# More row buffers in the first layer's expert sums, and half-size weight slots for the second context mixer

## The diff under test

1. Layer 0's ring grows. From place 66 it has 8 buffers: the two new ones lie in weight slots 2 and 3. From place 102 it has 9, from 200 it has 10 and from 328 it has 11: the new ones lie on the scores of tiles 0, 1 and 2, whose experts have been chosen by then. Layer 1 keeps its 6 and then 12. A new buffer is used at the place at which it joins.
2. The weights of `mix(1, CTX)` and `context_queries(1)` use slots 0 and 1 only, each seen as two halves with a semaphore of its own. A whole fill takes two halves and waits for the later of the fills that held them; a half fill takes the half that was filled longest ago. For all other fills the four slots go round as before.
3. POOL's wait for the last latent scores at place 66 is now made in both layers.
4. `out_nat` is one buffer, laid on `xnat0`, in place of four on the scores.

```diff
-ROW_RING, ROW_RING_LATE = 6, 12
+ROW_RING, ROW_BUFFERS = 6, 15
 GROW = 66
+ROWS_IN_SLOTS, ROWS_IN_ZONE, ROWS_IN_SCORES = (6, 7, 8, 9), (10, 11), (12, 13, 14)
+NEW_ROWS = ({GROW: ROWS_IN_SLOTS[2:], 102: ROWS_IN_SCORES[0:1], 200: ROWS_IN_SCORES[1:2], 328: ROWS_IN_SCORES[2:3]},
+            {GROW: ROWS_IN_SLOTS + ROWS_IN_ZONE})
...
+WHOLE = ("mod", "qk", "v", "r", "query")
+def fill_places():
+    last, loads, places = 2 * SLOTS * [-1], 2 * SLOTS * [0], []
     for n, what in enumerate(FILLS):
...
+        late_context = what[0] != "mod" and what[1:3] == (1, CTX)
+        if what[0] in WHOLE:
+            covers, starts = 2, (0, 2) if late_context else (0, 2, 4, 6)
+        else:
+            covers, starts = 1, (0, 1, 2, 3) if late_context else (0, 2, 4, 6)
+        at = min(starts, key=lambda a: max(last[a:a + covers]))
+        before = max(last[at:at + covers])
+        last[at:at + covers] = covers * [n]
+        loads[at] += 16
+        places.append((at, loads[at], before))
+    return places
...
 def row_buffers():
...
+        ring = list(range(ROW_RING))
         for p in range(NT[LAT] * PICKS):
...
+            new = NEW_ROWS[l].get(p, ())
+            ring = list(new) + ring
+            b = ring.pop(0)
+            ring.append(b)
+            landed[b] += 16
+            used.append((b, landed[b], last[b]))
...
-    out_nat = [place(f"out_nat{t}", [P, D], at=[area[CTX].end + t * PH * 2 * P * 4]) for t in range(NT[LAT])]
+    out_nat = place("out_nat", [P, D], at=[e[0]])
     xnat0 = place("xnat0", [P, KC, P], at=e)
...
-                if f >= SLOTS:
-                    hold(sp, *released(FILLS[f - SLOTS]))
+                w, _, before = FILL_PLACE[f]
+                if before >= 0:
+                    hold(sp, *released(FILLS[before]))
...
-                    if l == DEPTH - 1 and p == GROW:
-                        hold(pool, s_sm, 2 * 2 * DEPTH * PH)
-                    if before is not None and p >= ROW_RING:
+                    if p == GROW:
+                        hold(pool, s_sm, 2 * (2 * l + 2) * PH)
+                    if before >= l * NT[LAT] * PICKS:
                         hold(pool, s_pv[LAT], before + 1)
```

More of the change, by code:

```diff
@@ L117 @@
 FILL = {what: n for n, what in enumerate(FILLS)}
-def fill_values():
-    loads, values = SLOTS * [0], []
+WHOLE = ("mod", "qk", "v", "r", "query")
+def fill_places():
+    last, loads, places = 2 * SLOTS * [-1], 2 * SLOTS * [0], []
     for n, what in enumerate(FILLS):
[L124 to L129, removed]
+        late_context = what[0] != "mod" and what[1:3] == (1, CTX)
[9 more added lines that the diff above has]
+    return places
+FILL_PLACE = fill_places()
 def constants():
@@ L245, in row_buffers @@
 def row_buffers():
-    used, per_buffer, last = [], ROW_RING_LATE * [0], ROW_RING_LATE * [None]
+    used, landed = [], ROW_BUFFERS * [0]
+    last = [-1] * ROW_BUFFERS
     for l in range(DEPTH):
+        ring = list(range(ROW_RING))
         for p in range(NT[LAT] * PICKS):
[L250 to L255, removed]
+            new = NEW_ROWS[l].get(p, ())
[4 more added lines that the diff above has]
+            used.append((b, landed[b], last[b]))
             last[b] = l * NT[LAT] * PICKS + p
     return used
-assert GROW % ROW_RING == 0
 ROWS = row_buffers()
@@ L370, in build @@
         slot.append(place(f"slot{i}", [P, KC, WCOLS], at=[at]))
-        raw8.append(place(f"wraw{i}", [P, KC, P], at=[at]))
-        raw4.append(place(f"fraw{i}", [P, GROUPS, P], at=[at]))
+        for half in range(2):
+            raw8.append(place(f"wraw{2 * i + half}", [P, KC, P], at=[at + half * SLOT // 2]))
+            raw4.append(place(f"fraw{2 * i + half}", [P, GROUPS, P], at=[at + half * SLOT // 2]))
     def mix_area(s):
@@ L468, in build @@
     assert q[0] <= area[CTX].end
-    out_nat = [place(f"out_nat{t}", [P, D], at=[area[CTX].end + t * PH * 2 * P * 4]) for t in range(NT[LAT])]
     peer[LAT].wts = place("wts_lat", [P, NT[LAT], PICKS], at=e)
     peer[LAT].idx = place("idx_lat", [P, NT[LAT], PICKS], U32, at=e)
+    out_nat = place("out_nat", [P, D], at=[e[0]])
     xnat0 = place("xnat0", [P, KC, P], at=e)
     rows = [place(f"rows{i}", [P, 2, D], at=e) for i in range(ROW_RING)]
-    rows += [place(f"rows{ROW_RING + i}", [P, 2, D], at=[slots_at + i * SLOT]) for i in range(SLOTS)]
-    rows += [place(f"rows{ROW_RING + SLOTS + i}", [P, 2, D], at=[zone + i * 8 * D]) for i in range(2)]
-    assert len(rows) == ROW_RING_LATE and zone + 16 * D <= zone + 19456
+    rows += [place(f"rows{ROWS_IN_SLOTS[i]}", [P, 2, D], at=[slots_at + i * SLOT]) for i in range(SLOTS)]
+    rows += [place(f"rows{ROWS_IN_ZONE[i]}", [P, 2, D], at=[zone + i * 8 * D]) for i in range(2)]
+    rows += [place(f"rows{ROWS_IN_SCORES[t]}", [P, 2, D], at=[area[CTX].end + t * PH * 2 * P * 4]) for t in range(3)]
+    assert len(rows) == ROW_BUFFERS and 16 * D <= 19456
     diag = [place(f"diag{i}", [P, GL, P], at=e) for i in range(2)]
@@ L519, in build @@
         s_const, s_tab, s_x, s_cols = sem("const_loaded"), sem("tables_loaded"), sem("x_loaded"), sem("columns_loaded")
-        s_slot = [sem(f"slot{i}_loaded") for i in range(SLOTS)]
+        s_slot = [sem(f"half_slot{i}_loaded") for i in range(2 * SLOTS)]
         s_wlr, s_wab, s_init, s_table = sem("wlr_loaded"), sem("wab_loaded"), sem("states_loaded"), sem("fourier_loaded")
@@ L524, in build @@
         s_gv = [sem(f"ctx_v_rows{i}_gathered") for i in range(V_RING)]
-        s_rows = [sem(f"lat_rows{i}_gathered") for i in range(ROW_RING_LATE)]
+        s_rows = [sem(f"lat_rows{i}_gathered") for i in range(ROW_BUFFERS)]
         s_new, s_y = sem("new_state_stored"), sem("y_stored")
@@ L616, in loaded @@
         def loaded(what):
-            f = FILL[what]
-            return s_slot[f % SLOTS], FILL_VALUE[f]
+            at, landed, _ = FILL_PLACE[FILL[what]]
+            return s_slot[at], landed
         def slot_of(what):
-            return FILL[what] % SLOTS
+            at = FILL_PLACE[FILL[what]][0]
+            return at // 2 if what[0] in WHOLE else at
         def released(what):
@@ L651, in _ @@
                     sp.dma_start(xT[:, :, COLS[LAT]], x_sample).then_inc(s_x, 16)
-                if f >= SLOTS:
-                    hold(sp, *released(FILLS[f - SLOTS]))
+                w, _, before = FILL_PLACE[f]
+                if before >= 0:
+                    hold(sp, *released(FILLS[before]))
                 kind, l = what[0], what[1]
-                w, full = f % SLOTS, slot[f % SLOTS]
+                full = slot[w // 2]
                 if kind == "mod":
@@ L1137, in latent_sums @@
                             need(pe, s_xu[s], 2 * tile_no(l, s, t - 1))
-                        turn_out(l, s, t - 1, half, out_nat[t - 1])
+                        turn_out(l, s, t - 1, half, out_nat)
                 for half in range(2):
@@ L1143, in latent_sums @@
                     pe.wait_ge(s_xu[s], 2 * tile_no(l, s, t) + half)
-                    turn_out(l, s, t, half, out_nat[t])
+                    turn_out(l, s, t, half, out_nat)
             def last_norm(s, at):
@@ L1396, in sums_copied @@
                     act.wait_ge(s_pv[s], (tile_no(l, s, t) + 1) * PICKS)
-                    af(out_nat[t][:, :], pair[1][:, :], ACT.Copy).then_inc(s_on2, 1)
+                    af(out_nat[:, :], pair[1][:, :], ACT.Copy).then_inc(s_on2, 1)
                 for n in range(groups):
```

## The program it belongs to

```python
qry = (x @ w_query).reshape(n, 8, 2, 128)
s = einsum('nhpd,hpkd->nhpk', qry, sub_keys)          # 2 x 128 key scores a head
...                                                   # top 16 of each, top 16 of their sums
idx = take_along_axis(cidx, sel, axis=-1)             # 8 heads x 16 experts a token
a = gelu(einsum('nd,nhkd->nhk', x, expert_u[idx]))
out = einsum('nhk,nhkd->nd', softmax(top_s) * a, expert_v[idx])
```

## Where the time went without the edit

| | |
|---|---|
| three runs | 4804.44, 4805.03, 4808.74 us; median 4805.03 |
| the profiled execution | 4810.45 us, span 4808.7 us |
| busy in the span | PE 81%, DVE 64%, POOL 37%, ACT 32% |
| moved | 1585.31 MB, mean 330 GB/s |
| layer 0, gathers of the latents issued | 1091.5 to 2663.1 us |
| layer 1, gathers of the latents issued | 3442.6 us to near the end |

### Profiler output for the unedited kernel

One profiled execution on the slowest core, in us unless ns is written; L12 is line 12 of the kernel. 1 busy time (PEld: TensorE's weight loads), 2 busy tenths in 40 slices (PEclk: granted clock), 3 DMA queues, 4 the chain that ended last, 5 costly groups with the idle time before them and its releaser, 6 DMA issues.

```text
span 4808.7 us, 41459 instructions
## 1 busy us (share of the span) xinstructions
PE 3899.6 (81%) x11544; PEld 1921.8 (40%) x11544; DVE 3065.5 (64%) x6695; ACT 1533.8 (32%) x3808; POOL 1760.7 (37%) x1618
## 2 busy tenths in 40 slices
PE   5789779899877777788787789899997777777776
PEld 3675444344333333344352345444443322323322
DVE  8737888785566655555557576782356766666654
ACT  2433233212234334343222233232223322222222
POOL 0001557403333333333334343560134444443442
PEclk8799889999989999999999889899999999999999
DMA  8653889758999999999999676793489999999997
GB/s 311 227 196 116 291 293 396 299 204 314 364 355 370 370 362 366 368 394 389 386 381 361 261 243 227 279 403 124 168 339 385 415 421 421 416 416 421 417 412 308
DMA packets 278438, 1585.31 MB, mean 330 GB/s; under 512 B 31296, under 2 KB 38976, under 8 KB 130112
## 3 DMA queue, kind: packets, MB, share of 16 engines
q0 software_dynamic: 229344, 1394.71, 74.0%
q1 hardware_dynamic: 44256, 183.75, 10.3%
q10 hardware_dynamic: 4608, 4.20, 0.3%
HBM read 1577.82 MB, written 4.72 MB: 329 GB/s over the span
## 4 chain that ended last, share of the span: by engine, by line
PE 33%; DMA 31%; DVE 10%; issue 6%; ACT 6%; POOL 3%; DVEq 3%; ACTq 1%; POOLq 0%; SPq 0%
PE pair L784 31%; DMA rows<-in_expert_rows,idx_lat 30%; DVE rows L1740 3%; POOL rows L756 2%; ACT L1168 2%; ACT diag L1168 2%; DVE acc L1789 1%; PE pair L920 1%; DVE ubuf_ctx L1740 1%; DMA vbuf_ctx<-in_expert_rows,idx_ctx 1%; PE pair L925 1%; DVEq L1783 1%; ACT coef L1168 1%; DVEq L1610 1%; DVE hist_lat L1607 1%
## 5 line engine op out<-in xcount | busy, mean ns | idle before, releaser
L784 PE MATMUL pair<-rows,diag 128*128 128x512 f32 x4096 | 2011.3, 640 | 604.4 <-ACT diag L1168 576.3
L756 POOL DMA_INDIRECT rows<-in_expert_rows,idx_lat x1024 | 1145.7, 1119 | 1761.2 <-PE pair L784 1489.7
L784 PEld LDWEIGHTS pair<-rows,diag 128*128 128x128 f32 x4096 | 794.2, 203 | 1741.3 <-issue 865.8
L1740 DVE CUSTOM_DVE_ANT_0 rows<-hT,rows 128x1024 f32<-128x1024 f32 x768 | 940.1, 1225 | 815.2 <-DMA rows<-in_expert_rows,idx_lat 808.8
L1168 ACT ACTIVATE gel<-araw 128x2 f32<-128x2 f32 (+1 forms) x576 | 116.8, 203 | 2029.7 <-DVE araw L1740 2001.4
L784 PE MATMUL pair<-hT,slot 128*128 128x512 f32 (+1 forms) x2048 | 575.3, 439 | 26.2 <-DVE hT L1469 16.3
L1740 DVE CUSTOM_DVE_ANT_0 rows<-xnat,rows 128x1024 f32<-128x1024 f32 x256 | 313.3, 1225 | 287.8 <-DMA rows<-in_expert_rows,idx_lat 285.4
L729 POOL DMA_INDIRECT ubuf_ctx<-in_expert_rows,idx_ctx x256 | 294.8, 1151 | 490.1 <-DVE araw L1740 310.6
L784 PEld LDWEIGHTS pair<-hT,slot 128*128 128x128 f32 x2048 | 315.9, 194 | 279.0 <-issue 264.9
L1168 ACT ACT_TABLE_LOAD x322 | 413.1, 1283 | 31.7 <-DVE mT_lat L1633 15.1
L1168 ACT ACTIVATE diag<-cst,coef 128x128 f32<-128x128 f32 x1024 | 355.0, 393 | 36.4 <-issue 1.0
(11 more groups left out here) (312 smaller groups left out, 2960.2 us busy)
## 6 DMA issues: line engine op xcount, KB each, us to landing
slot<-in_w_query SPq DMA_DIRECT2D x32, 1024.0 KB, 5.0
modw<-in_w_mod_turned POOLq DMA_DIRECT2D x28, 1024.0 KB, 5.4
slot<-in_w_qk SPq DMA_DIRECT2D x16, 1024.0 KB, 6.6
slot<-in_w_v SPq DMA_DIRECT2D x16, 1024.0 KB, 6.0
slot<-in_w_r SPq DMA_DIRECT2D x16, 1024.0 KB, 6.8
wraw<-in_w_zg SPq DMA_DIRECT2D x32, 512.0 KB, 6.8
wraw<-in_w_zf SPq DMA_DIRECT2D x32, 512.0 KB, 6.8
wraw<-in_w_gla_out SPq DMA_DIRECT2D x32, 512.0 KB, 6.7
```

The lines of the kernel that those rows point to most:

```text
L756: pool.indirect_dma_start(rows[buffer].rearrange("p q d -> p (q d)"), None, uv_rows, bass.IndirectOffsetOnAxis(ap=index[:, p // PICKS, p % ...
L784: return pe.matmul(out, lhsT, rhs, start=first, stop=last)
L1740: v.tensor_tensor_reduce(row, x, row, 1.0, 0.0, ALU.mult, ALU.add, araw[group % 3][:, j:j + 1]).then_inc(s_dot, 1)
```

## Expected

The prediction took layer 0 from place 66 to be bound by the round of its six buffers. Savings of 76, 22, 7 and 11 us made -116 us, giving 4690 us, range 4655 to 4755.

## Timing with the edit

Change in run time: -2.6%.

| | before | after |
|---|---|---|
| median of four runs | 4804.73 us | 4677.34 us (4670.95 to 4681.33) |
| ratio | | 0.9738 [0.9727, 0.975] |
| profiled execution | 4810.45 us, span 4808.7 | 4676.79 us, span 4675.0 |

The change is worth 127 us by the medians, 134 us between the two profiled executions. 4690 had been forecast, with a range of 4655 to 4755. The lines of code moved by 19: the matmul helper of line 784 is now at 803, the gather of line 756 at 775, the key loads of 719 at 738, the dot of 1740 at 1759.

The account below looks back on a forecast made before the run.

Parts of the forecast that it names:

- The bound: Layer 0 from place 66: bound by the round of six buffers, 18.2 us, of which 9.6 lie outside the transfer.
- A: Layer 0, 1303 to 2000 us, 230 places: the larger ring saves 76 us, between 38 and 88.
- B: Layer 0, 2000 to 2440 us, merge and output weights: saves 22 us, the middle between 31 and 13.
- rival 1: Layer 0: GB/s per DMA share stays, only the share goes to 1.00; -66 us, 4739 us, chance 0.15.
- C: Layer 0, 2440 to 2570 us, the late queries: key-load waits and a busy PE leave -7 us, between 0 and -12.
- D: Layer 0, 2570 to 2663 us: 33.5 MB at 417 GB/s saves 11 us, between 6 and 13.
- PE: Layer 0 from place 66: PE as next bound; 1077 us of work in 1244 would be 87% busy, so it fits.
- Rival 2: Layer 0: PE and its order bind, mixer blocks stall the rows; -47 us, 4758 us, chance 0.10.
- The halves: Late context mixer and query weights in two slots: cost 0; query loads have 17.5 us and need 9.5.
- rival 4: Queries and merges: weights land late behind a full ring; landing at 32 us loses all 116 us; over 4805, chance 0.05.
- The rule against it: Layer 0: HBM binds at about 358 GB/s, so nothing is left to gain and the sum would be 0.

Follow-up runs that it names:

- experiment 6: The change, with the keys of the late context queries loaded on SP's queue behind each head's query load: 4675.98 us, ratio 0.9728 to the kernel before.
- experiment 1: The kernel before with the weight slots seen as halves, layer 0 keeping its six buffers: 4802.66 us, ratio 0.9995 to the kernel before.
- experiment 7: The change with one slot in place of two for the eight late queries: 4686.70 us, ratio 0.9751 to the kernel before.

## Review

### Why the prediction was right, point by point

**The bound.** Layer 0 was bound by the round of six buffers. The ladder from 5 to 8 shows it: -1 buffer costs 190 us, +1 (from place 102) gives 96, +2 gives all. The 9.6 us outside the transfer that I worked out from one window holds at 9.4 to 9.6 for rings of 5, 6, 7 and 8.

**A.** 81 against 76. With 8 buffers I had 12.0 us for the transfer at 2.70 us a place; in the change 620.6 us over 230 places are 2.70, and the landing with eight is 12.8. The new length is the 621 of the forecast; the 5 us more come from the base, 701.7 us by the cuts where the prediction's window had 697. But one term of it was right by luck. I allowed 0.05 a place (12 us) for engines not yet full with 8 buffers. They were full at once: places 66 to 101 took 2.67 us each, less than the whole, at a share of 1.01 and 416 GB/s (1306.6:1402.4). What took the 12 us is 5 MB more than the 253.89 that I counted: 258.92 MB were moved in A's 620.6 us, at the ceiling of 417.

**B.** 34 against 22: the one term that was mis-sized, and 12 of the 19 us by which the sum was short. I took the middle between a ceiling of 417 and one of 399 GB/s, because the share of 0.97 at 387 seemed to say that weights and rows together go slower. They don't: B runs at 417 with a share of 1.01, and its 406.2 us are even under the floor of 409, since 169.31 MB were moved in them and not 170.45. GB/s for a full share rose from 399 to 413, so the share in a half-empty window overstates how full it is. This is also the end of rival 1, which rested on the same reading; it would have given 4739.

**C.** 8 against 7, but the reasons are not settled. POOL does stand before the key loads, 16.7 us at the longest, and three of them lie on the chain that ended last in C of the change (experiment 6 shows one); whether they cost time by themselves stays open. PE is busy 108.6 of 123.8 us, and the query pitch stayed at 10.4 us, where I had let it shrink to 9.3 with the pace of the places. Yet PE doesn't set C alone: 53% of that chain is row gathers and 7% PE's matmuls, and DMA runs at 401 GB/s with a share of 0.98. The 49.70 MB moved there would take 119 us at 417, so all causes together cost C some 5 us. The shares of the chain in 2333:2457, as far as the view prints them:

```profile
by line: DMA rows<-in_expert_rows,idx_lat 53.2%; issue 11.5%; DVE rows L1759 8.7%; PE pair L803 6.7%; POOL rows L775 4.2%; DVE hot_late_ctx L1731 2.0%; DVE hot_late_ctx L1735 2.0%; DVEq L1737 1.8%; DVEq L1730 1.7%; POOL skT_late_ctx L738 1.
```

**D.** 11 against 11.

**PE.** Busy 515 + 343 + 109 + 63 = 1030 of 1232 us, 84%; I had said 87%. The row matmuls took less, and the granted clock in A and B is 0.96 and 0.95 where it was 0.92, so PE spent more of the time at its upper level of 2.4 GHz. It saved PE time; that it saved no kernel time is argued from the full DMA share, not tried. Rival 2 (PE's order) can have a part in C alone. (DVE, which the prediction gives as 61% busy, is at 60% by its four windows; nothing hangs on it.)

**The halves.** 0 in experiment 1, as costed. The cover was named rightly, and experiment 7 shows the price when half of it goes: PE stands 20 us. The break-even of rival 4, loads that land after 32 us, was never near: the medians of the 0.5 and 1 MB loads of the change in 1420:2300 are 7.9 to 10.2 us. The rule cited there, that each DMA engine goes round its queues packet by packet (the Trainium skill, "DMA: Bandwidth & Descriptors", "Queues, rings and completion order"), agrees with what the rows show: gathers at 21.7 us and weights at 9.4 us in the same window, and key loads of one size at 18.9 us behind the gathers and 7.5 us on SP's queue.

**The rule against it** (the Trainium skill, "DMA: Bandwidth & Descriptors", "Where 436 GB/s comes from", about 358 GB/s from HBM, which it works out as a core's half of its stack's 716) does not agree with this trace if it is read as a bound of one core: 417 GB/s over 1027 us of layer 0 and 1074 of layer 1.

**Still open.** Which of the buffers 9 to 11 are worth anything: 8 gives 2.78 us a place and 9 to 11 give 2.77, and the totals can't tell them apart. What the key loads on POOL's queue cost, and what sets C. Whether GROW = 60 brings the few us that were expected of it. That GROW = 54 gains nothing before place 66 of layer 0 is measured; that POOL's wait is the whole reason was read from the trace and not tried by itself.

### What to carry to other kernels

A ring of buffers has a round: the time outside the transfer, which doesn't change, plus the landing time, which grows once the engines are full. Measure both from the trace and add buffers until (outside + landing while the engines are not full)/buffers falls clearly under the time that full DMA engines need for a place. Here that sum is 9.5 + 7.8 = 17.3 us, from the ring of five: over six it is 2.88, over seven 2.47, and a place needs 2.77. Seven buffers nearly got there (2.80), eight did, and all further ones only stretched the queue. Take the ceiling from a stretch that has reached it, not from the GB/s per share of one that has not. And when POOL stops waiting at one place it waits at the next. Before you move a load to another queue, look at what will stand behind it there: here the keys on SP's queue held up the query weights, and the experiment no longer told what the first wait had cost.

### What the runs showed of the hardware that I had not expected

- Weights and gathers together reach the rate of gathers alone: 417 GB/s in 1927.2:2333.4, where some 4700 of 26138 packets are of 2 to 8 KB, as in layer 1.
- A load on SP's queue lands in 9.4 us (1 MB) or 7.9 us (0.5 MB, `in_w_out`) where the gathers beside it take 21.7 us, and in 9.5 and 7.7 us where they take 9.3. A 128 KB key load takes 18.9 us on POOL's queue behind such gathers and 7.5 us on SP's.
- With one buffer fewer the landing time fell from 9.0 to 7.8 us, more than the 0.2 to 0.4 that I had allowed, so taking a buffer away costs less than the plain round says (190 us against 232).
- The granted clock of TensorE (the mean of its two levels, 1.2 and 2.4 GHz, over a stretch) rose from 0.92 to 0.96 in the first window, where PE went from 78% to 83% busy (545 of 697 us, 515 of 621), and was 0.90 in 1420:2300 with five buffers, where PE was 74% busy (650 of 880).
